# Third expert matrix issued from ScalarE's DMA queue instead of SyncE's

**Profile.** How to read it: one execution, slowest core, us unless ns; L and a number is a source line. 1 busy time by engine, 2 the same in 40 slices (tenths; PEclk the granted TensorE clock), 3 DMA queues, 4 the chain that set the end, 5 groups by cost and what they waited for, 6 DMA issues and landing times.

```text
span 983.1 us, 12443 instructions
## 1 busy us (share of the span) xinstructions
PE 893.4 (91%) x4502; PEld 562.3 (57%) x4502; DVE 593.9 (60%) x954; ACT 279.2 (28%) x470; POOL 312.9 (32%) x234
## 2 busy tenths in 40 slices
PE   3898898999899999999999999999988989889993
PEld 1688796988899999856633333333333333333331
DVE  2589696859211542236257776767766666657767
ACT  4374636572243432012212112111112111111113
POOL 0046262637255545222223223213313131313101
PEclk9799899999999999999799999999999999999997
DMA  9962182646464348445699999999999999999961
GB/s 343 357 223 97 75 261 89 235 143 222 171 232 165 117 152 289 177 177 214 231 364 418 409 415 412 422 422 396 413 394 409 400 391 404 400 417 406 415 280 66
DMA packets 59561, 285.69 MB, mean 291 GB/s; under 512 B 6623, under 2 KB 11007, under 8 KB 47220
## 3 DMA queue, kind: packets, MB, share of 16 engines
q1 hardware_dynamic: 55908, 278.63, 73.2%
q0 software_dynamic: 2480, 3.11, 1.1%
q10 hardware_dynamic: 1120, 3.24, 0.9%
HBM read 286.80 MB, written 3.19 MB: 295 GB/s over the span
## 4 chain that ended last, share of the span: by engine, by line
PE 60%; DMA 19%; DVE 14%; ACT 4%; issue 2%; SPq 1%; DVEq 0%; POOL 0%; ACTq 0%
PE bank L1066 12%; PE bank L1079 8%; PE bank L866 7%; PE bank L868 7%; PE bank L867 7%; DMA ring<-in_w 7%; DMA slot<-in_w 6%; PE bank L922 4%; PE bank L1067 4%; DMA gate_w<-in_w 3%; DVE xcy L1642 3%; DVE xcy L2001 3%; DMA ring<-in_w_ada 2%; PE bank L1048 2%; PE bank L802 1%
## 5 line engine op out<-in xcount | busy, mean ns | idle before, releaser
L471 POOL TENSOR_TENSOR subs<-ring,subs 128x1024 fp32r<-128x1024 f32 x69 | 177.9, 2586 | 221.9 <-ACT subs L1195 221.9
L866 PE MATMUL bank<-h_hl,subs 128*128 128x384 f32 x488 | 167.8, 344 | 12.0 <-ACT lru L1274 4.5
L867 PE MATMUL bank<-h_hl,subs 128*128 128x384 f32 x488 | 165.7, 340 | 0.0
L868 PE MATMUL bank<-h_hl,subs 128*128 128x384 f32 x488 | 165.5, 339 | 0.0
L1976 DVE TENSOR_TENSOR lru<-bank,cp 128x512 f32<-128x512 f32 x186 | 116.1, 677 | 55.0 <-PE bank L1048 55.0
L1066 PE MATMUL bank<-ring,x_T 128*64 128x512 f32 x256 | 119.1, 610 | 8.2 <-DMA ring<-in_w 3.6
L1067 PE MATMUL bank<-ring,x_T 128*64 128x512 f32 x256 | 117.7, 604 | 0.0
L1985 DVE TENSOR_TENSOR hg<-hg,lru 128x512 f32<-128x512 f32 x186 | 116.5, 678 | 0.0
L866 PEld LDWEIGHTS bank<-h_hl,subs 128*128 128x128 f32 x488 | 92.8, 190 | 19.3 <-issue 9.6
L647 POOL COPY idx<-lists 64x1 uint32 (+1 forms) x31 | 5.5, 177 | 292.2 <-PE bank L1026 292.2
L1195 ACT ACTIVATE subs<-ring 128x1024 fp32r<-128x1024 f32 x72 | 76.1, 1059 | 70.6 <-PE bank L868 69.5
(11 more groups left out here) (239 smaller groups left out, 1521.9 us busy)
## 6 DMA issues: line engine op xcount, KB each, us to landing
ring<-in_w SPq DMA_DIRECT2D x48, 2048.0 KB, 27.7
slot<-in_w SPq DMA_DIRECT2D x36, 2048.0 KB, 27.4
ring<-in_w_in SPq DMA_DIRECT2D x14, 2048.0 KB, 8.0
ring<-in_w_ada SPq DMA_DIRECT2D x12, 2048.0 KB, 9.2
gate_w<-in_w SPq DMA_DIRECT2D x12, 2048.0 KB, 27.0
ring<-in_w_rnn_out SPq DMA_DIRECT2D x2, 2048.0 KB, 8.4
ring<-in_w_conv_out SPq DMA_DIRECT2D x2, 2048.0 KB, 8.1
ring<-in_w_o SPq DMA_DIRECT2D x2, 2048.0 KB, 8.4
```

Of the source, the lines that this page charges most:

```text
L471: eng.tensor_tensor(pair[:, 1], src, pair[:, 0].bitcast(F32), ALU.subtract).then_inc(done, 1)
L866: eng.matmul(ps[:, 0:T], pair[:, 1, k, :], x[:, 0, k, :], start=(k == 0), stop=False)
L867: eng.matmul(ps[:, 0:T], pair[:, 0, k, :], x[:, 1, k, :], start=False, stop=False)
L868: mm = eng.matmul(ps[:, 0:T], pair[:, 0, k, :], x[:, 0, k, :], start=False, stop=(k == KD - 1))
```

**Old kernel.**

| what | value |
|---|---|
| time, median of 3 runs | 986.14 us (985.75 to 986.23) |
| the profiled execution | 984.83 us, span 983.1 us |
| PE busy | 893.4 us (91%) |
| ACT busy | 279.2 us (28%) |
| SyncE's DMA queue (q1) | 278.63 MB, 73.2% of 16 engines' span |
| ScalarE's DMA queue (q10) | 3.24 MB, 0.9% |
| 2 MB loads in the expert loop, issue to landing | 27.6 to 29.3 us, median by buffer |

**Task.**

```python
for e in range(N_EXPERTS):                                  # 32
    z = jax.nn.silu(t @ p['w1'][e]) * (t @ p['w3'][e])      # w1, w3: 1024 x 512
    y = y + gates[:, e:e + 1] * (z @ p['w2'][e])            # w2: 512 x 1024
```

**Change tried.** SyncE no longer issues w2 from expert 3 on. ScalarE issues w2 of expert e+2 just behind its silu of expert e, on its own DMA queue, into the same buffer and with the same semaphore. The silu waits for the first products of expert e, which is also what SyncE waited for before that load. SyncE still issues w2 of experts 0 to 2, and all of w1 and w3.

```diff
@@ load_expert(e, s), SyncE
                 load(e, s, 0)
                 multiplied_out(e - 3)
                 load(e, s, 1)
-                multiplied_in(e - 2)
-                load(e, s, 2)
@@ expert(i, s), ScalarE
                 eng.activation(sil, bank[2][HALF:P, :], ACT.Silu).then_inc(silu_done, 1)
+                ahead = not (isinstance(i, int) and (i * LAP + s < 1 or i * LAP + s + 2 >= NE))
+                if ahead:
+                    n = moe_slot((s + 2) % LAP, 2)
+                    eng.dma_start(moe_slots[n], w2c_v[e + 2]).then_inc(moe_landed[n], 16)
                 first = isinstance(i, int) and i == 0 and s == 0
                 if not last and not first:
                     rows_copy(e + 1)
```

**Predicted.** The prediction took the expert loop to be bound by its weight transfers, with TensorE close behind. Later landing of w3 of expert 30 was to add 4 us, with ScalarE's issue nearly free, giving 990.0 us, range 978 to 995.

**Effect.** New time over old: 1.0080, so slower.

The changed kernel takes 995.56 us (median of 13 runs, 989.35 to 1000.65) and the kernel before, beside it, 986.23 us (13 runs, 983.96 to 989.39). The ratio is 1.0080, with a 95% interval of 1.0064 to 1.0097: about 7.9 us lost (the two medians by themselves are 9.3 us apart). The profiled execution took 993.38 us, with a span of 991.6 us (before 984.83 and 983.1).

The account below looks back on a forecast made before the run.

Parts of the forecast that it names:

- A second queue adds nothing to full engines: Expert loop: no byte is removed and the sixteen engines are already full at 432 GB/s, so only the order changes.
- The way to the other side: Expert loop: two queues fill gaps between transfers, the 17.1 us of waits vanish, 969 us; over 0.2% faster had chance 0.31.
- ScalarE's issue is nearly free: Behind each expert's silu: issuing w2 costs almost nothing, since ScalarE idles 0.44 us there for the transposed rows.
- w2 lands early, w1 and w3 late, and the debt falls due at the end: Expert loop: w2 lands about an expert early, w1 and w3 later; at a fixed rate the delay moves to the end.
- about 5 us later: End of the loop: w3 of expert 30 lands near 940.8 us instead of 935.5, less where w2 of 31 still shares.
- The step that failed: End of the loop: two loads of 4.9 us each remain behind w3 of expert 30, with the last byte near 950.5.
- All that follows moves with it: After w3 of expert 30 lands: everything behind it shifts by the same delay, plus 4 us.

**Why the prediction was right in kind and short in size.**

The forecast was 990.0 us against 986.1, 4 us or 0.4% slower, in a range of 978 to 995; measured is a ratio of 1.0080, 7.9 us slower. On 986.1 us that is 994.0 us, near the top of the range; the median of the changed kernel by itself, 995.56 us, lies just above it. The main cause: w2, issued early on ScalarE's queue, went ahead of w3 of expert 30, the last load that TensorE waits for, and that load landed 8.8 us later than before. Point by point:

- **A second queue adds nothing to full engines: right.** From 520 to 920 us the DMA engines carried 408 GB/s with one queue and 408 with two, share 1.01 both times. The way to the other side that the forecast feared, that two queues fill gaps between transfers and end TensorE's 17.1 us of waits for weights, did not happen: the waits grew to 21.6 us.
- **ScalarE's issue is nearly free: right.** Its idle time between the silu and the copy of the transposed rows, where the issue stands, was 13.3 us over 30 experts before and after, so the copy came no later.
- **w2 lands early, w1 and w3 late, and the debt falls due at the end: right, and the main cause.** w2 landed 15.3 us after its issue, where it used to wait in line behind w1 and w3 and took nearly twice as long; w3 of expert 30, the last load that TensorE waits for, landed at 944.36 us instead of 935.52, and everything behind it moved along. With only the w2 loads of experts 30 and 31 moved to ScalarE's queue, the kernel took 995.20 us, a loss of 0.90% (0.75 to 1.05), the whole of it, and its trace is as before up to expert 27. With the 17 loads of experts 3 to 19 moved and the rest in the old order, the time was 985.88 us, that of before (ratio 1.0004, 0.9992 to 1.0016). So the loss is what stands ahead of the last awaited load, and no cost per load of the second queue shows.
- **The size, "about 5 us later", rounded to 4: too small.** The step that failed put w3 of expert 30 near 940.8 us, by counting two loads of 4.9 us back from a last byte near 950.5 us, 15 us behind that landing before the change. But four loads stood behind it before, and at 4.9 us those are 19.6 us, not 15. The last of them, w2 of expert 31, indeed landed near 955.1 us, 27.6 us after its issue at 927.5:

```profile
L568 SPq DMA_DIRECT2D gate_w<-in_w x1: 332/332/332, 927.5 to 927.5; - x1
DMA to landing us min/median/max: 27.6/27.6/27.6
```

In the changed kernel the last landing is that of w3 of expert 31, near 957.2 us, 30.0 us after its issue at 927.2:

```profile
L568 SPq DMA_DIRECT2D ring<-in_w x1: 332/332/332, 927.2 to 927.2; - x1
DMA to landing us min/median/max: 30.0/30.0/30.0
```

That is 12.8 us behind w3 of expert 30, not 9.7: w1 of expert 31, beside which w2 of expert 31 was in flight until 950.5 us, landed 8.0 us behind it, and w3 another 4.9. From 19.6 to 12.8 us are 6.8 us; the last landing came 2.1 us later, 1.0 of them from the start of the loop; together the 7.9 us by which w3 of expert 30 moved within the loop. The forecast's 5 was partly luck: its 15 us were 4.6 too short and its 9.7 us 3.1 too short, and these two errors largely cancelled.

What misled it is that nearly all bytes have been moved before the last loads have landed. The stretch behind the landing of w3 of expert 30 in the kernel before, and then in the changed one, with its two weight queues (packets, MB, share):

```profile
935.50:955.00 19.50, 18.72 (x87) 7.38 (x89) 12.23 (x21) 2.55 (x5) 0.00 (x0) 1.00 0.76 321
```

```profile
944.40:957.00 12.60, 11.96 (x58) 5.09 (x60) 7.78 (x14) 1.36 (x3) 0.00 (x0) 1.00 0.59 252
...
q1 hardware_dynamic: 157, 2.18, 40.6%
q10 hardware_dynamic: 77, 1.00, 18.7%
```

Before, four loads (8.4 MB) had not landed at 935.5 us, but only 19.5 us x 321 GB/s = 6.3 MB were still to be moved. After, three loads (6.3 MB) had not landed at 944.4 us, and only 3.2 MB were left, 1.0 MB of it on ScalarE's queue: about half of w2 of expert 31, which was issued at 936.3 us and in flight for 14.2 us. The difference of the two remainders is 3.1 MB, 1.5 loads; at 5.14 us for a load that is 7.6 us, the same size by another way.

The trace also shows how a load ends. Its semaphore rises in sixteen steps, and the last of them is the landing. For w3 of expert 30 the eighth step came at 931.12 us before and at 937.61 after, 5.5 us later within the loop and near the forecast. The last step moved more: before, it came at 935.52, 3.4 us behind the fifteenth; after, at 944.36, 4.9 us behind. With only the last two w2 loads on ScalarE's queue it came 5.8 us behind; with those two in the old order, 3.1 us (the 17 loads of experts 3 to 19 moved) and 2.2 us (all but the last two moved). So the part of the load that lands last lost more than the rest. Whether it is one of the 16 engines that carries it, and why it trails, no run shows.

- **"All that follows moves with it": right, and it can't be hurried.** From that landing to the end of the span it took 47.6 us before and 47.2 after. TensorE needs 14.4 us for an expert and the transfers 15.4, so a delay is made up by 1 us for each expert at most. With the w2 loads of the last two experts alone put back in the old order, the kernel took 990.29 us, still 0.41% (0.22 to 0.61) over that of before: the waits for weights ended at expert 27, but only 3 of 7 us came back in the four experts that were left.

Two edits that were to tell the causes apart did not, because each left the engines short of work: issuing w2 one expert later on ScalarE's queue (0.76% slower) moved 2.8 MB less by 940 us, and putting w2 first on a single queue (0.73% slower) let the rate fall to 372 GB/s in one stretch. They suggest only that a load issued later than its buffer allows costs lead. How much of the loss would remain with w2 just in time and the engines kept full was not tried.

**What to carry to other kernels.**

Here, with the DMA engines full, a second queue only changed the order, and the loads that it let through early were paid for by those that the compute waited for next. List the loads in the order in which they are needed, find the last one that anything waits for, and count, in loads, how much more is carried ahead of it; times the duration of a load, that is about the change in time (here 1.5 loads of 5.14 us, 7.7 us, for 7.9 measured; the half load could be read only from the trace after the change). Count landings against landings, and don't mix a landing with the last busy stretch of the engines. A delay in the middle matters only as far as the faster engine can't make it up before the end; here it made up at most 1 us for each expert.

**What the runs showed of the hardware that was not expected.**

- **Gathers take longer beside two busy queues.** Those of the tokens' rows, issued by GpSimd, took 8.7 us from issue to landing with one weight queue and 11.6 us with two (11.3 us with 17 of the w2 loads on the second, 8.7 us with two of them). The Trainium skill, "DMA: Bandwidth & Descriptors", section "Queues, rings and completion order", says that each engine goes round-robin between the queues it has work for; a gather that shares with two queues and not one fits that. No wait of an engine for them shows here.
- **TensorE's clock fell after the longer waits.** In the changed kernel TensorE was nearly idle from 656 us until weights landed at 659.0, and then (PE clock in the column before the last two):

```profile
656.00:658.00 2.00, 0.11 (x2) 0.00 (x0) 1.13 (x2) 1.18 (x2) 0.00 (x0) 1.00 0.98 385
658.00:660.00 2.00, 0.84 (x4) 0.40 (x6) 0.25 (x1) 0.00 (x0) 0.00 (x0) 1.00 1.06 424
660.00:662.00 2.00, 2.00 (x8) 0.86 (x6) 0.00 (x0) 0.00 (x0) 0.00 (x0) 0.50 1.04 442
662.00:664.00 2.00, 2.00 (x7) 0.43 (x4) 0.00 (x0) 0.00 (x0) 0.00 (x0) 0.64 1.00 418
664.00:666.00 2.00, 2.00 (x11) 0.74 (x11) 1.79 (x3) 0.00 (x0) 0.00 (x0) 1.00 0.98 410
```

For some 3 us it was granted half of full speed, the 1.2 GHz level of the two, and was then back at 2.4 GHz. From that landing to the expert's silu it took 10.0 us (659.02 to 669.04), where an expert at full clock takes 8.3 (935.52 to 943.84 before). With the first 17 w2 loads moved, waits of up to 5.3 us in the middle stayed and the clock averaged 0.98 from 520 to 920 us (1.00 before), and the time was still that of before: in a stretch that the transfers set, this costs nothing at the end.
